# The first expert's tokens, selected by one-hot matmuls in a one-core hybrid decoder layer

## What was changed

TensorE makes expert 0's `xgT` itself: for each of eight pieces and two halves, three accumulating matmuls with a piece of `tok` as the stationary operand and the one-hot matrix of the expert's slots as the moving one. The first gather is left out. The store of x1 stays, for the other experts. ScalarE's scaling of `tok` and VectorE's next one-hot matrix wait until the selection is done.

```diff
         def one_round(r):
-            gather(r * NE)
+            if not isinstance(r, int):
+                gather(r * NE)
             step(r * NE, 0, False)
...
+        def first_tokens():
+
+            for i in range(3):
+                pe.wait_ge(x1_ready[i], 1)
+            for q in range(2):
+                for t in range(4):
+                    for h in range(2):
+                        out = ps[:, XT + q, P * t + C * h:P * t + C * (h + 1)]
+                        for i, (t0, m) in enumerate(TILES):
+                            last = pe.matmul(out, tok[0:m, i, HD * h + 4 * q + t:HD * (h + 1):HK],
+                                             onehot[0:m, i, h, :], start=(i == 0), stop=(i == 2))
+                last.then_inc(xgT_full, 1)
+
         def tokens(n):
 
-            pe.wait_ge(gathered, 16 * n + 16)
+            pe.wait_ge(gathered, 16 * n)
...
                 last.then_inc(counted, 1)
-            tokens(n)
+                first_tokens()
+            else:
+                tokens(n)
             each_expert(pe, r, step)
...
             act.wait_ge(x1_stored, 16 * 3)
+            act.wait_ge(xgT_full, 2)
...
                 dve_more_rounds(dve, steps, link)
+                dve.wait_ge(xgT_full, 2)
             each_expert(dve, r, step)
```

## The program it belongs to

```
x <- LayerNorm(ALPHA * x + concat(y_A, y_B, y_C) @ w_out)          # x1
x <- LayerNorm(ALPHA * x + HierMoE(x))

hg = jnp.einsum('nd,edf->nef', xt, w_gate)       # 16 experts, d 2048, f 512
hu = jnp.einsum('nd,edf->nef', xt, w_up)
a = jax.nn.silu(hg) * hu * combine[:, :, None].astype(x.dtype)
out = jnp.einsum('nef,efd->nd', a, w_down)
```

## Where the time went without the edit

| | before |
|---|---|
| median of 3 runs | 1012.3 us (1011.66 to 1013.6) |
| the profiled execution: its time, its span | 1012.74 us, 1010.9 us |
| PE busy | 843.4 us, 83% of the span |
| DVE, ACT, POOL busy | 258.0, 215.8, 78.4 us |
| mean granted clock of TensorE | 0.923 of full speed |
| share of the chain that ended last | PE 54%, DMA 39% |
| DMA engines' busy share, 450 to 470 us | 0.51 |
| the same, 470 to 490 us and 490 to 500 us | 1.01, 1.02 |
| first gather: issue, and time on the chain | 456.55 us, 4.42 us |

### Profiler output for the unedited kernel

The page is one execution under the profiler, slowest core; times in us unless marked ns, Lnnn a source line. Parts: engine busy times, 40 slices in busy tenths (PEclk is TensorE's granted clock), DMA queues, the critical chain, the costliest instruction groups (busy, mean ns, idle before and its releaser), DMA issues.

```text
span 1010.9 us, 11856 instructions
## 1 busy us (share of the span) xinstructions
PE 843.4 (83%) x4598; PEld 551.4 (55%) x4598; DVE 258.0 (26%) x370; ACT 215.8 (21%) x242; POOL 78.4 (8%) x77
## 2 busy tenths in 40 slices
PE   5999999999999999877988777887778788787820
PEld 4989989999999999743333222222222222222210
DVE  5363423335744444450000000000000000000017
ACT  5233412322224232213111101110111011110011
POOL 0100000000000000040111001101110011100005
PEclk8999978999999999777999999989999999998975
DMA  9644322544457442576999999999999999999953
GB/s 285 226 128 132 124 91 86 164 139 151 136 178 237 126 150 99 225 295 223 404 414 412 419 409 404 403 424 407 411 413 421 414 411 413 410 422 407 360 165 113
DMA packets 89965, 284.42 MB, mean 281 GB/s; under 512 B 7146, under 2 KB 59808, under 8 KB 63562
## 3 DMA queue, kind: packets, MB, share of 16 engines
q1 hardware_dynamic: 83676, 265.61, 67.8%
q0 software_dynamic: 4672, 10.51, 4.1%
q10 hardware_dynamic: 1590, 7.92, 2.3%
HBM read 273.64 MB, written 16.78 MB: 287 GB/s over the span
## 4 chain that ended last, share of the span: by engine, by line
PE 54%; DMA 39%; DVE 3%; ACT 1%; issue 1%; SPq 1%; POOLq 0%; ACTq 0%; DVEq 0%
DMA gu_w<-in_expert_w_up 36%; PE ps L426 12%; PE ps L427 12%; PE ps L428 12%; PE ps L1145 10%; PE ps L1165 2%; PE ps L1096 1%; PE ps L1087 1%; DMA x_rows<-tok 1%; DMA tok<-sum_rows 1%; PE ps L512 1%; PE ps L511 1%; DVE tok L1414 1%; SPq L953 1%; DMA sum_rows<-yout,result_row 1%
## 5 line engine op out<-in xcount | busy, mean ns | idle before, releaser
L1145 PE MATMUL ps<-gu_w,xgT 128*64 128x512 f32 x1024 | 252.7, 641 | 67.8 <-DMA gu_w<-in_expert_w_up 66.9
L1145 PEld LDWEIGHTS ps<-gu_w,xgT 128*64 128x64 f32 x1024 | 73.7, 146 | 232.7 <-issue 132.9
L426 PE MATMUL ps<-xT_hi,w_hi 128*128 128x320 f32 x544 | 170.3, 313 | 1.0 <-DVE xT_lo L742 1.0
L427 PE MATMUL ps<-xT_lo,w_hi 128*128 128x320 f32 x544 | 169.5, 312 | 0.0
L428 PE MATMUL ps<-xT_hi,w_lo 128*128 128x320 f32 x544 | 169.5, 312 | 0.0
L571 DVE TENSOR_TENSOR w_lo<-raw,w_hi 128x2048 fp32r<-128x2048 f32 x50 | 114.0, 2288 | 146.1 <-ACT w_hi L565 146.1
L1165 PE MATMUL ps<-down_w,aT 128*64 128x512 f32 x512 | 123.5, 627 | 10.5 <-ACT aT L1243 10.5
L565 ACT ACTIVATE w_hi<-raw 128x2048 fp32r<-128x2048 f32 x50 | 95.3, 1912 | 146.1 <-PE ps L428 142.2
L426 PEld LDWEIGHTS ps<-xT_hi,w_hi 128*128 128x128 f32 x544 | 103.6, 190 | 1.4 <-DVE xT_lo L742 1.1
L427 PEld LDWEIGHTS ps<-xT_lo,w_hi 128*128 128x128 f32 x544 | 103.5, 190 | 0.0
L428 PEld LDWEIGHTS ps<-xT_hi,w_lo 128*128 128x128 f32 x544 | 103.4, 190 | 0.0
(11 more groups left out here) (199 smaller groups left out, 520.1 us busy)
## 6 DMA issues: line engine op xcount, KB each, us to landing
gu_w<-in_expert_w_gate SPq DMA_DIRECT2D x64, 1024.0 KB, 20.1
gu_w<-in_expert_w_up SPq DMA_DIRECT2D x64, 1024.0 KB, 27.5
down_w<-in_expert_w_down SPq DMA_DIRECT2D x64, 1024.0 KB, 26.7
raw<-in_w_in SPq DMA_DIRECT2D x34, 1024.0 KB, 5.2
raw<-in_w_out SPq DMA_DIRECT2D x16, 1024.0 KB, 5.2
tok<-in_x_prompt SPq DMA_DIRECT2D x2, 1024.0 KB, 6.0
x_rows<-tok ACTq DMA_DIRECT2D x2, 1024.0 KB, 5.0
sum_rows<-tok ACTq DMA_DIRECT2D x2, 1024.0 KB, 4.3
```

The source lines that it names most:

```text
L426: pe.matmul(out, wh[:, t, col], hi[:, kt, :], start=(n == 0 and t == 0), stop=False)
L427: pe.matmul(out, wh[:, t, col], lo[:, kt, :], start=False, stop=False)
L1145: last = pe.matmul(ps[C * side:C * (side + 1), GU, :], x, w[:, :, c, FH * side:FH * (side + 1)], start=(j == 0 and c == 0), stop=(j == PAI ...
```

## A guess before measuring

TensorE and a wait were taken to bound the kernel where the change acts, weight loads from about 470 us. A restart 5 us later plus about 3 us for stores gave 1012.3 + 8 = 1020.3 us, range 1016 to 1027.

## Measured

Slower: a run takes 2.3% more time than it did.

The changed kernel takes 1034.57 us (1034.14 to 1038.78, four runs) against 1012.95 us for the kernel before on the same chip: slower, ratio 1.023 (95% interval 1.0205 to 1.0254).

A forecast was written before the change was run, and what follows sets the result against it.

The forecast's parts named there:

- the weight stream restarts when expert 0's first block ends: At expert 0's first block (L1145): the weight queue restarts when it frees its buffer, near 475 us, 5 us later.
- About 10 records at 0.25 us, then 86 at 0.14 us: In the selection on TensorE: the cost of its 96 records, from 456.26 us to an end near 471 us.
- the clock rises some 3 us into the selection: In the selection, starting at 456.26 us: TensorE works without a pause since 453.2 us, so the clock rises near 459 us.
- a record at the full clock costs 0.14 us: In the selection: priced from the slot matmuls with the same stationary size, six records in 0.85 us at the full clock.
- the weight load sets the pace and 64 columns hide behind it: In the selection's matmuls: the load of the 128x128 f32 stationary sets the pace, 64 columns hidden behind it.
- the first block runs at the full clock, 3.43 us: Expert 0's first block, after the selection and about 0.7 us of copy and hand-over: 3.43 us at full clock.
- About 3 us more for the `sum_rows` stores: In the DMA queues: 2.6 MB of stores wait for the selection, then mostly fall among the weights, about 3 us more.
- The way to a faster kernel that was named: In the selection: loads overlap fully, a record costs 0.053 us, restart about 4.5 us earlier, 1007.8 us; chance of faster 0.04.

## Review

### Why the prediction was wrong

The direction was right and the size was not: 8 us slower was forecast, 1016 to 1027 us, and 1034.57 us was measured, 21.6 us over the 1012.95 us of the kernel before.

The main cause of the measured outcome: the selection takes 28.97 us of TensorE, 96 records of 0.302 us, at a moment when the weight stream waits for it. What it replaces, from the end of the count matmuls to the end of the transposes, was 6.7 us. With the operands exchanged (24 records of 512 columns in place of 96 of 64) the same selection took 8.0 us, 10.6 us with the copies and transposes that it then needs, and the kernel 1017.88 us, so some 17 of the 22 us belong to the form of these matmuls.

- That the weight stream restarts when expert 0's first block ends, and that the end moves with it: it held. That block ended 22.25 us later, counted from the slot matmuls, and the weight stream after it was as long as before (498.5 and 498.3 us).
- "About 10 records at 0.25 us, then 86 at 0.14 us": this is the step that failed. It gave 14.5 us for the selection, which took 28.97 us. It rests on two assumptions, and both were wrong.
- One, that the clock rises some 3 us into the selection because TensorE works without a pause. It stayed at 0.50 for the whole selection. With 64 moving columns after every weight load it had not risen after 29 us, with 128 columns not after 32 us; and when two blocks of 512-column matmuls ahead had raised it, it fell 5.7 us into the selection. With the operands exchanged, 512 moving columns, it rose 4.6 us into the selection. What kept it down in the other forms stays open. The Trainium skill, "TensorE: Matmul & The Clock Gate", Part 1, says that the gate is set by how busy the PE has been. Taken as the busy share that a profile shows, this trace does not agree: 27.78 of 28.00 us busy, and 0.50.
- Two, that a record at the full clock costs 0.14 us as the slot matmuls' do. Those read 128 neighbouring columns as weights; the selection reads every eighth. At the full clock that the wide blocks gave, six records took 1.71 us with every eighth column and 0.95 us, 0.16 us each, with neighbours. At the half clock they took 1.81 and 1.66 us. So had only the clock risen, the 16 groups of six would still have cost about 27 us, an estimate from these groups; with clock and neighbours about 15 us, near what was forecast.
- That the weight load sets the pace and 64 columns hide behind it: it held between full tiles, 0.24 us a record at the half clock with 64 and with 128 columns. It did not hold at the change to the 64-row tile and back, 0.37 us for every six records. The slot matmuls that gave the price have the same three tiles, but with 2 moving columns the change cost them 0.15 us at the half clock; the difference is about 3.5 us over the 16 groups.
- That the first block runs at the full clock, 3.43 us: it took 6.43 us, since the clock was still at half. That is the other 3 us.
- About 3 us more for the `sum_rows` stores, 2.6 MB, which now wait for the selection: none here. They begin 1.7 us after the first block in both kernels, and because the block is as long in both, they are done as the weights restart. Where the block was shorter, the cost appeared: with the operands exchanged the block took 3.65 us, 1.18 MB of the stores moved after the first weight packet, and the stretch to the last down matmul was 3.7 us longer. So the term fits the forecast's mechanism once the block is fast, but no run takes the stores out.
- The way to a faster kernel that was named, a record that costs only its 64 columns: no record of the selection came near it. Its price of 0.053 us was also that of a whole matmul, two records; by the block it was read from (16 records of 512 columns in 3.43 us) it is 0.027 us a record.

Together: 14.5 us more for the records and 3.0 us more for the block are, to 0.1 us, the 17.4 us by which the restart was missed (22.25 against about 4.85 us). The 3 us for the stores, which did not come, hid a part of it: the time was missed by 14.3 us.

### What to carry to other kernels

Price a matmul from a row that has its stationary operand's access as well as its size: f32 weights at a step of eight took 0.24 us a record at either clock, neighbouring ones 0.11 to 0.16 us at the full clock and 0.21 us at half. Do not count on a full clock because PE looks busy: look in the trace for a stretch of the same form and read its granted clock. Where one operand is narrow, make that one the stationary, so that the wide one streams: here this was 24 records and 8 us in place of 96 records and 29 us, and still no gain over the gather that it replaces (1017.88 against 1012.78 us). And ask what a faster step lets start sooner: there the weights met the stores of `sum_rows`.

### What the runs showed of the hardware that was not expected

- The step of the stationary operand matters mostly at the full clock: the selection's weight loads (128 f32 columns, 128 or 64 rows) had a median of 188 ns with neighbouring columns and 334 ns with every eighth; at the half clock six records took 1.66 and 1.81 us. The eight transposes of `xg` also read every eighth column as weights and took 1.09 us at the full clock, 0.14 us each. So not every read at that step is slow; what sets the transposes apart from the f32 matmuls, which show as two records each, was not tried.
- A change of the stationary operand from 128 to 64 rows and back cost 0.37 us for every six records at the half clock with 64 moving columns and 0.15 us with 2: the load started 0.07 us before the end of the matmul ahead of it, between full tiles with 64 columns 0.29 us before.
- TensorE can be at the half clock while PE is busy in all of a stretch: 28 us in the changed kernel, 31.8 us with 128 columns, 26.5 us with neighbouring columns.
